# Merging two filter products and reordering DVE's queue around the low parts of a gated trunk layer

## The diff under test

Three parts. In the gate stage DVE evicts gate chunk j behind fewer low parts: `lead` is 2 for the first chunk and 3 for the others, instead of 4. Behind the residual, one low part instead of three stands between x2's second half and the multiplication by its gain. In the up stage the products of the two older taps become one multiplication over a window with overlapping rows, for which the taps are laid out chunk by chunk on the host. The sum of the two products and its addition to `up_t` come one iteration later, the sum between the two low parts and the addition behind them. ACT's silu of the second to last chunk moves from down's piece 1 to piece 2.

```diff
+        def older_windows(i):
+            row, _, column = blocks(("up", i), T).ap
+            return bass.AP(tensor=blocks(("up", i), T).tensor, offset=blocks(("up", i), T).offset,
+                           ap=[row, [1, HALO], [T, 4], [1, OWN]])
+        def older_weights(i):
+            a = PARAM_AT["ffn_taps"]
+            return params[:, a:a + HALO * 2 * FB].rearrange("p (t b) -> p t b", t=HALO)[:, :, 4 * i:4 * i + 4].unsqueeze(3)\
+                .broadcast_to([P, HALO, 4, OWN])
...
-                    feature = c // 2 * FB + 2 * i + c % 2
+                    feature = 4 * i + c
...
                 if j == 0:
                     last_tap(UP_CHUNKS - 1)
-                if j == 1:
+                if j == 2:
                     silu(UP_CHUNKS - 2)
...
-                split_past("gate", j, "piece", 1, lead=4)
+                split_past("gate", j, "piece", 1, lead=min(j + 1, 3))
                 take_gate(j)
...
             add_residual(1)
-            split_past("up", 0, "piece", 0)
+            split_past("up", 0, "piece", 0, lead=2)
             take_gained(8)
...
-            def early_taps(i):
-                dve.wait_ge(tap_ready, i + 1)
-                for tap in (1, 0):
-                    ins = nc.vector.tensor_tensor(four(taps[:, i % 2 * 2 + tap, :, :]), four(blocks(("up", i), T)[:, :, tap:tap + OWN]),
-                                                  tap_weights(i, tap), ALU.mult)
-                then(ins)
-                then(nc.vector.tensor_tensor(taps[:, i % 2 * 2, :, :], taps[:, i % 2 * 2, :, :], taps[:, i % 2 * 2 + 1, :, :], ALU.add))
+            def take_older(i):
+                dve.wait_ge(tap_ready, i + 1)
+                ins = nc.vector.tensor_tensor(taps[:, i % 2 * 2:i % 2 * 2 + 2, :, :], older_windows(i), older_weights(i),
+                                              ALU.mult)
+                ins.then_inc(older_ready, 1)
+
+            def sum_older(i):
+                dve.wait_ge(older_ready, i + 1)
+                ins = nc.vector.tensor_tensor(taps[:, i % 2 * 2, :, :], taps[:, i % 2 * 2, :, :], taps[:, i % 2 * 2 + 1, :, :],
+                                              ALU.add)
+                ins.then_inc(older_summed, 1)
 
             def add_taps(i):
+                dve.wait_ge(older_summed, i + 1)
                 nc.vector.tensor_tensor(up_t[:, i % 3, :, :], up_t[:, i % 3, :, :], taps[:, i % 2 * 2, :, :], ALU.add)\
                     .then_inc(taken[BANK[("up", i)]], 1)
 
             for i in range(UP_CHUNKS):
+                split_past("up", i, "piece", 1, lead=4)
+                if i >= 2:
+                    sum_older(i - 2)
                 split_past("up", i, "piece", 1, lead=5)
+                if i >= 2:
+                    add_taps(i - 2)
                 if i >= 1:
-                    early_taps(i - 1)
-                    add_taps(i - 1)
+                    take_older(i - 1)
             for j in range(len(DOWN)):
                 split_past("down", "piece", j, lead=5)
+                if j == 0:
+                    sum_older(UP_CHUNKS - 2)
                 if j == 1:
-                    early_taps(UP_CHUNKS - 1)
+                    add_taps(UP_CHUNKS - 2)
+                    take_older(UP_CHUNKS - 1)
+                if j == 2:
+                    sum_older(UP_CHUNKS - 1)
                 if j == 3:
                     add_taps(UP_CHUNKS - 1)
```

More of the change, by code:

```diff
@@ L365, in trunk @@
         scale_ready = sem("scale_ready")
+        older_ready, older_summed = sem("older_ready"), sem("older_summed")
         tap_ready, silu_ready, act_ready = sem("tap_ready"), sem("silu_ready"), sem("act_ready")
@@ L1259, in _ @@
                 .then_inc(scale_ready, 1)
-            def four(t):
-                return t.rearrange("p (h b) c -> p h b c", h=2)
-            def early_taps(i):
+            def take_older(i):
                 dve.wait_ge(tap_ready, i + 1)
-                for tap in (1, 0):
-                    ins = nc.vector.tensor_tensor(four(taps[:, i % 2 * 2 + tap, :, :]), four(blocks(("up", i), T)[:, :, tap:tap + OWN]),
-                                                  tap_weights(i, tap), ALU.mult)
-                then(ins)
-                then(nc.vector.tensor_tensor(taps[:, i % 2 * 2, :, :], taps[:, i % 2 * 2, :, :], taps[:, i % 2 * 2 + 1, :, :], ALU.add))
+                ins = nc.vector.tensor_tensor(taps[:, i % 2 * 2:i % 2 * 2 + 2, :, :], older_windows(i), older_weights(i),
[6 more added lines that the diff above has]
+                ins.then_inc(older_summed, 1)
             def add_taps(i):
+                dve.wait_ge(older_summed, i + 1)
                 nc.vector.tensor_tensor(up_t[:, i % 3, :, :], up_t[:, i % 3, :, :], taps[:, i % 2 * 2, :, :], ALU.add)\
@@ L1376 @@
     rel = np.concatenate([np.asarray(rel_bias), bucket_rows()], axis=1)
+    ffn_bias, ffn_taps = (np.asarray(v).reshape(-1, 2, UP_CHUNKS, 2 * P).transpose(0, 2, 1, 3) for v in (ffn_conv_b, ffn_conv_w))
     vectors = [np.asarray(a) for a in (norm_mix, norm_mem, norm_ffn, b_gate, conv_w, q_norm, q_norm, k_norm, k_norm,
-                                       mq_norm, mk_norm, ffn_conv_b, ffn_conv_w)]
+                                       mq_norm, mk_norm, ffn_bias, ffn_taps)]
     columns = features(np.concatenate([v.reshape(-1) for v in vectors]))
```

## What the kernel has to compute

```python
h = rms_norm(x, norm_mix)
# one projection of h: conv branch, attention branch, memory branch, and 3 gates
g_conv, g_attn, g_mem = split(sigmoid(g + b_gate))
merged = g_conv * y_conv + g_attn * y_attn + g_mem * y_mem
x = x + merged @ w_o
h = rms_norm(x, norm_ffn)
up = causal_dwconv(h @ w_up, ffn_conv_w, ffn_conv_b)   # 3 taps, 5632 features
gt, val = split(up)
x = x + (silu(gt) * val) @ w_down
```

## Where the time went without the edit

| | before |
|---|---|
| measured time, median of 2 runs | 255.1 us (254.53 to 255.68) |
| time of the profiled execution | 254.38 us |
| its span on the slowest core | 252.2 us |
| PE busy | 232.5 us (92%) |
| DVE busy | 207.3 us (82%) |
| ACT busy | 180.5 us (72%) |
| GpSimd busy | 54.2 us (21%) |
| high parts, ACT L724 | 65 of 1876 ns, 120.2 us |
| low parts, DVE L989 | 65 of 2276 ns, 146.1 us |
| chain that ended last, by engine | PE 50%, DVE 41%, DMA 4%, issue 2% |
| read from HBM | 76.04 MB, 303 GB/s over the span |

### Profiler output for the unedited kernel

The page is one execution under the profiler, slowest core; times in us unless marked ns, Lnnn a source line. Parts: engine busy times, 40 slices in busy tenths (PEclk is TensorE's granted clock), DMA queues, the critical chain, the costliest instruction groups (busy, mean ns, idle before and its releaser), DMA issues.

```text
span 252.2 us, 3008 instructions; the slowest of 8 cores (249.9 to 252.2 us)
## 1 busy us (share of the span) xinstructions
PE 232.5 (92%) x1080; PEld 144.9 (57%) x1080; DVE 207.3 (82%) x219; ACT 180.5 (72%) x254; POOL 54.2 (21%) x44
## 2 busy tenths in 40 slices
PE   0599999999999999799999999799999999997793
PEld 0336687776666467466666654266666666685450
DVE  0314989895799999999859948999999999999934
ACT  2313865948979979988587759479999999998200
POOL 0001440002013000000000000220556667777210
PEclk9999999999999999999999999999999999999999
DMA  6999999999999999899999999999999999998401
GB/s 151 273 346 350 330 303 340 334 331 352 329 350 339 344 322 321 303 291 318 307 335 335 335 343 342 338 366 322 343 351 337 346 348 339 335 299 302 83 0 42
DMA packets 12296, 76.76 MB, mean 304 GB/s; under 512 B 1422, under 2 KB 1784, under 8 KB 3834
## 3 DMA queue, kind: packets, MB, share of 16 engines
q1 hardware_dynamic: 11760, 75.44, 89.6%
q10 hardware_dynamic: 522, 1.14, 1.7%
HBM read 76.04 MB, written 0.27 MB: 303 GB/s over the span
## 4 chain that ended last, share of the span: by engine, by line
PE 50%; DVE 41%; DMA 4%; issue 2%; ACT 1%; POOL 1%; SPq 0%; ACTq 0%
DVE stage_lo L989 31%; PE bank L469 12%; PE bank L471 11%; PE bank L470 11%; DMA stage<-w_q_dram 4%; PE bank L482 4%; DVE taps L1269 3%; PE bank L506 3%; PE bank L553 3%; PE bank L694 2%; DVE taps L1272 2%; DVE up_t L1275 2%; PE bank L702 1%; POOL stat L926 1%; PE bank L703 1%
## 5 line engine op out<-in xcount | busy, mean ns | idle before, releaser
L989 DVE TENSOR_TENSOR stage_lo<-stage,w_hi 128x2048 fp32r<-128x2048 f32 (+1 forms) x65 | 146.1, 2276 | 9.1 <-ACT w_hi L724 8.9
L724 ACT ACTIVATE w_hi<-stage 128x2048 fp32r<-128x2048 f32 (+1 forms) x65 | 120.2, 1876 | 6.4 <-DMA stage<-w_mq_dram 2.8
L469 PE MATMUL bank<-w_hi,h_hi 128*66 128x512 f32 (+1 forms) x192 | 76.8, 400 | 1.4 <-DVE h_lo L1017 1.4
L470 PE MATMUL bank<-stage_lo,h_hi 128*66 128x512 f32 (+1 forms) x192 | 75.6, 394 | 0.0
L471 PE MATMUL bank<-w_hi,h_lo 128*66 128x512 f32 (+1 forms) x192 | 75.6, 394 | 0.0
L926 POOL TENSOR_TENSOR stat<-stat,neg_half 128x2 f32<-128x2 f32 (+3 forms) x7 | 11.2, 1599 | 143.4 <-DVE stat L1022 143.4
L469 PEld LDWEIGHTS bank<-w_hi,h_hi 128*66 128x66 f32 (+1 forms) x192 | 26.4, 138 | 18.0 <-DVE h_lo L1017 2.3
L471 PEld LDWEIGHTS bank<-w_hi,h_lo 128*66 128x66 f32 (+1 forms) x192 | 26.2, 137 | 18.2
L470 PEld LDWEIGHTS bank<-stage_lo,h_hi 128*66 128x66 f32 (+1 forms) x192 | 26.3, 137 | 15.3
L952 POOL TENSOR_TENSOR act<-up_t 128x128 f32<-128x128 f32 x11 | 19.1, 1732 | 33.0 <-ACT up_t L896 33.0
L742 ACT ACTIVATE tok<-bank,stat 66x512 f32<-66x512 f32 x14 | 9.6, 685 | 16.2 <-PE bank L482 8.5
(11 more groups left out here) (128 smaller groups left out, 220.6 us busy)
## 6 DMA issues: line engine op xcount, KB each, us to landing
stage<-w_up_dram SPq DMA_DIRECT2D x22, 1024.0 KB, 9.0
stage<-w_gate_dram SPq DMA_DIRECT2D x12, 1024.0 KB, 13.4
stage<-w_down_dram SPq DMA_DIRECT2D x8, 1024.0 KB, 10.1
stage<-w_conv_dram SPq DMA_DIRECT2D x6, 1024.0 KB, 28.2
stage<-w_branch_dram SPq DMA_DIRECT2D x6, 1024.0 KB, 6.5
stage<-w_o_dram SPq DMA_DIRECT2D x4, 1024.0 KB, 7.7
stage<-w_q_dram SPq DMA_DIRECT2D x4, 512.0 KB, 10.9
stage<-w_mk_dram SPq DMA_DIRECT2D x2, 1024.0 KB, 19.2
```

Source lines behind the costliest of these rows:

```text
L469: nc.tensor.matmul(dst, x_hi, hi, start=first, stop=False)
L470: nc.tensor.matmul(dst, x_hi, lo, start=False, stop=False)
L724: nc.scalar.activation(w_hi[:, s % SPLIT_SLOTS, 0:WIDTH[PIECES[n]]], staged(n), ACT.Copy).then_inc(hi_ready, 1)
L989: nc.vector.tensor_tensor(stage_lo[:, n % STAGE_SLOTS, part], staged(n), w_hi[:, s % SPLIT_SLOTS, part].bitcast(f32), ALU.subtract).then_i ...
```

## Measured

Run time went up by 3.4%.

The changed kernel takes 263.34 us (median of 11 runs, 262.63 to 264.45) beside 254.51 us of the kernel before (10 runs on the same chip). The ratio is 1.0341, with a 95% interval of 1.0318 to 1.0365: 3.4% slower. The forecast was 265 us, in a range of 260.5 to 269.

The account below looks back on a forecast made before the run. DVE was taken to set the pace in up's chunks, with the late addition closing a loop through ACT's silu: 255.1 + 11.3 (loop) - 1.4 (gate stage) = 265.0 us, range 260.5 to 269.

Parts of the forecast that it names:

- The loop's mechanism and period: Up's chunks: silu 0.31, high part 1.86, two low parts 2.20 each, sum and addition 0.43 each, about 7.4 us against 6.14 to 6.25.
- DVE's idle time: Up's chunks: DVE would sit idle about 1.5 us in each iteration, waiting for ACT's high part.
- the end does follow DVE's last low part: Kernel's end: it follows DVE's last low parts, so nearly all of the loop's 11.3 us is paid.
- the price of a turn: Up's eight iterations and once more into down's first piece: 9 x 1.25 = 11.3 us lost to the loop.
- The 1.4 us for the gate stage: Gate stage: evictions ahead of low parts can remove PE's one 1.4 us wait on DVE's gate eviction.
- The rival that failed: Up's chunks: overlooked slack absorbs ACT's silu wait; 11 x 0.3 = 3.3 us plus 1.4 saved, 250.4 us; no chance of its own.

## Looking back

### Why the prediction was right

**The main cause.** The change is slower because the addition of the older taps, one iteration later, closes a loop between DVE and ACT. ACT does the silu of a chunk ahead of the next high part and cannot start it before DVE has added the taps; DVE now adds them behind both of its low parts, and its next low part needs that next high part. The changed kernel runs 7.34 us an iteration in the stage where `up` is computed, where the kernel before ran 6.14 to 6.26, with DVE idle for 1.58 us and ACT for 1.69 us in each. Two runs show it from both sides. With the deferral of the addition alone put into the kernel before, it took 263.87 us, as much as with the whole change (263.34). With the whole change in place but ACT's silu moved between the two high parts of the next iteration and DVE's queue left as changed, it took 254.16 us, and DVE's waits for high parts were gone from that stage. The kernel before took 254.5 to 254.9 us in these comparisons.

**The loop's mechanism and period were right, the period in part by luck.** The forecast added up silu, one high part, two low parts, the sum and the addition to 7.4 us; 7.34 us was measured. In the chain of the changed kernel the silu delays the high part by 0.22 us where 0.31 was taken, and the sum and the addition take 0.34 us each where 0.43 was taken: together 0.27 us too much. The high part took 1.91 us instead of 1.86, the low part behind the wait 2.29 instead of 2.20, and the handovers between the engines, 0.04 us, were left out: together 0.18 us too little. These errors nearly cancel. DVE's idle time was put at 1.5 us a turn and was 1.58.

**The bill.** From the first low part behind the scale (the factor that the norm ahead of `up` gives) to the end of the last low part it is, by the times of the chain, 86.4 us (163.86 to 250.24 us), against 76.2 us in the kernel before (165.20 to 241.44 us): 10.1 us more. DVE idles 14.6 us in this stretch, in nine waits of 1.58 us and one of 0.36 us, where it did not idle before, and it works 4.5 us less. It works less mainly for two reasons. Product, sum and addition of a chunk fill 1.3 us of its queue instead of 1.6 to 1.7. And with GpSimd working in DVE's idle time, its pairs of low parts stay free of what they met before; rows of the chain in the kernel before:

```profile
179.53 4.40 DVE stage_lo L989 x2
...
191.78 4.67 DVE stage_lo L989 x2
```

That is seven pairs with 0.27 us each. Behind the last low part both kernels need 10.8 us, so the end does follow DVE's last low part, as was forecast. Ahead of the stretch the changed kernel is 1.3 us earlier, and 10.1 - 1.3 is 8.8 us, the whole difference of the spans (261.0 and 252.2 us).

**The term that was mis-sized** is the price of a turn. The forecast had nine turns of 1.25 us, 11.3 us; the nine, with the short wait behind them, cost 10.1 us together, and the eight in the stage of `up` 9.0 (58.8 us instead of 49.8), 1.12 us each. The turn was taken at 7.4 us and is 7.35 on average, and an iteration of the kernel before was taken at 6.15 us and is 6.22 on average, since its later pairs of low parts take 4.67 us. The 1.4 us for the gate stage came out at 1.3 us. The wait at the gate eviction is gone, and both halves of x2 are added 1.7 us earlier; 0.4 us of that are lost again between x2 and the low part behind the scale, so the new place of x2's second half shows no gain there. In all the forecast had 9.9 us, and 8.8 us was measured (263.34 - 254.51). Another 0.6 us between 265.0 and 263.34 us is the kernel before, taken at 255.1 us and measured at 254.51.

**The rival that failed.** The other side of the forecast was a kernel of 250.4 us: the wait at the silu absorbed, and 0.3 us saved in each of 11 chunks. The wait was not absorbed. But even without the loop the time is not reached. With the single product and the early evictions, and the addition in its own iteration, the kernel took 252.81 us; with the addition late and the silu moved out of the loop, 254.16 us. The sum and the addition behind low parts do save 0.1 us each (0.34 us instead of 0.44 and 0.43 in the chain), but with the silu moved GpSimd takes it back: its three operations per chunk then fall on the starts of DVE's operations and lengthen them by 0.60 us an iteration. With GpSimd's work left out for nine chunks, the same queues ran at 5.67 us an iteration instead of 6.27, and the kernel took 250.76 us, although setting the left-out product to zero cost it some 2.3 us ahead of the stage.

**The gates and x2.** With the gate evictions and x2's second half behind fewer low parts, and nothing else changed, the kernel took 253.66 us beside 254.89 us. x2 was added 2.1 us earlier, the first low part behind the scale started 1.7 us earlier and the last one ended 1.3 us earlier. On the way the low parts met GpSimd's work earlier: pairs of 4.67 us instead of 4.40 already from the third chunk on.

### What to carry to other kernels

Before an instruction moves later in one engine's queue, find who waits for it, and what stands behind that waiter in its own queue. If the first engine's next work needs something from behind the waiter, the two queues form a loop, and an iteration takes the sum around it wherever that is more than either engine's own work. The waiter can often move too: here one high part later in its queue removed the loop. And an engine that does small work beside a long stream of another is priced by where its operations fall, not by its busy time.

### What the runs showed of the hardware that was not expected

DVE and GpSimd hold each other up, in both directions. A GpSimd product of 128x128 takes 0.46 us while DVE multiplies from a PSUM bank or idles (in the changed kernel). In the kernel before it had a mean of 1.73 us beside low parts and up to 2.52 us, and with the whole change in place but the silu moved it stood once for 5.58 us. A low part that starts while GpSimd's operation runs takes 2.43 to 2.47 us from start to start instead of 2.20.

The Trainium skill, SBUF — State Buffer, has a rule for this. By its section Who interferes with whom, a DVE instruction with two SBUF inputs contends with a GpSimd instruction that reads SBUF, and a DVE instruction with at most one SBUF input, outside the 2-port perf modes, does not. By its section SBUF: two separate sides, whichever of the two starts first holds the shared pair of ports for its whole length, and the other waits. The traces agree: the low part reads `stage` and `w_hi`, both in SBUF, and loses 0.23 to 0.27 us. The GpSimd operation of 5.58 us stood beside two low parts, a sum and an addition, all with two SBUF inputs, and ended at 182.64 us, 0.42 us after DVE had come to the product of the taps at 182.22 us, which has one input in PSUM.

So the loop had one good side. It opened a gap of 1.58 us on DVE at just the time when GpSimd has work, and for seven pairs of low parts that alone is 1.9 us. GpSimd's busy time in the changed kernel fell from 54.2 to 26.6 us with the same 44 instructions. That is nowhere near enough to pay for nine such gaps.
